# Hybrid decoder step: the three products of a weight tile as three passes over its sixteen blocks

**Profile.** The page is one execution under the profiler, slowest core; times in us unless marked ns, Lnnn a source line. Parts: engine busy times, 40 slices in busy tenths (PEclk is TensorE's granted clock), DMA queues, the critical chain, the costliest instruction groups (busy, mean ns, idle before and its releaser), DMA issues.

```text
span 1155.6 us, 19677 instructions
## 1 busy us (share of the span) xinstructions
PE 1124.7 (97%) x8166; PEld 1092.8 (95%) x8166; DVE 597.6 (52%) x862; ACT 396.8 (34%) x533; POOL 70.3 (6%) x116
## 2 busy tenths in 40 slices
PE   8999999999999999999999999999999999999993
PEld 6999999988899999999999999999999999999993
DVE  5974444412435767665555557554454455454444
ACT  6633322211234445443333334333333333322230
POOL 0024000000001000000000000000000000022221
PEclk9999999999999999999999999999999999999996
DMA  7556675533444333258888834444555544464432
GB/s 262 204 165 217 217 268 185 172 110 146 157 162 148 110 110 110 73 165 281 270 278 273 270 116 164 164 164 165 170 173 173 176 148 146 146 229 154 145 109 91
DMA packets 63768, 201.81 MB, mean 175 GB/s; under 512 B 6336, under 2 KB 36624, under 8 KB 45264
## 3 DMA queue, kind: packets, MB, share of 16 engines
q1 hardware_dynamic: 58352, 185.64, 47.1%
q0 software_dynamic: 2464, 10.94, 2.8%
q10 hardware_dynamic: 2880, 4.20, 1.0%
HBM read 193.53 MB, written 11.41 MB: 177 GB/s over the span
## 4 chain that ended last, share of the span: by engine, by line
PE 93%; DMA 2%; DVE 2%; issue 1%; ACT 0%; SPq 0%; POOL 0%; DVEq 0%; ACTq 0%; POOLq 0%
PE bank L1039 27%; PE bank L1041 27%; PE bank L1040 27%; PE bank L1128 3%; DMA raw<-in_stream 1%; DMA y_t<-in_x_t 1%; DVE y_out L1022 1%; PE bank L1232 1%; PE bank L1148 1%; DVE h_lo L675 0%; PE bank L1169 0%; PE bank L1225 0%; PE bank L1247 0%; DVE w_lo L648 0%; PE bank L1147 0%
## 5 line engine op out<-in xcount | busy, mean ns | idle before, releaser
L1039 PE MATMUL bank<-h_hi,w_hi 128*128 128x320 f32 x1568 | 491.2, 313 | 2.3 <-DVE w_lo L648 2.1
L1041 PE MATMUL bank<-h_hi,w_lo 128*128 128x320 f32 x1568 | 485.2, 309 | 0.0
L1040 PE MATMUL bank<-h_lo,w_hi 128*128 128x320 f32 x1568 | 485.1, 309 | 0.0
L448 ACT ACTIVATE w_hi<-raw 128x2048 fp32r<-128x2048 f32 x138 | 264.4, 1916 | 629.5 <-PE bank L1041 574.0
L648 DVE TENSOR_TENSOR w_lo<-raw,w_hi 128x2048 fp32r<-128x2048 f32 x138 | 321.0, 2326 | 164.6 <-ACT w_hi L448 164.6
L1039 PEld LDWEIGHTS bank<-h_hi,w_hi 128*128 128x128 f32 x1568 | 295.0, 188 | 7.4 <-issue 4.4
L1040 PEld LDWEIGHTS bank<-h_lo,w_hi 128*128 128x128 f32 x1568 | 295.1, 188 | 0.5
L1041 PEld LDWEIGHTS bank<-h_hi,w_lo 128*128 128x128 f32 x1568 | 294.9, 188 | 0.0
L1039 PE MATMUL bank<-oz_hi,w_hi 128*128 128x320 f32 x256 | 79.0, 309 | 1.8 <-issue 1.8
L1039 PE MATMUL bank<-mrg_hi,w_hi 128*128 128x320 f32 x256 | 79.1, 309 | 1.0 <-DVE w_lo L648 1.0
L1040 PE MATMUL bank<-oz_lo,w_hi 128*128 128x320 f32 x256 | 79.0, 309 | 0.0
(11 more groups left out here) (282 smaller groups left out, 1060.3 us busy)
## 6 DMA issues: line engine op xcount, KB each, us to landing
raw<-in_stream SPq DMA_DIRECT2D x142, 1024.0 KB, 5.0
cmp_t<-in_cmp_pages SPq DMA_DIRECT2D x32, 128.0 KB, 4.2
kt_moba<-in_moba_k SPq DMA_DIRECT2D x16, 256.0 KB, 5.6
kt_mem<-in_mem_k SPq DMA_DIRECT2D x8, 512.0 KB, 6.7
vs_moba<-in_moba_v SPq DMA_DIRECT2D x16, 256.0 KB
vs_mem<-in_mem_v SPq DMA_DIRECT2D x8, 512.0 KB
out_win_old<-in_cache_win POOLq DMA_DIRECT2D x8, 512.0 KB, 4.0
y_t<-in_x_t POOLq DMA_DIRECT2D x1, 2560.0 KB, 11.4
```

The source lines that it names most:

```text
L448: nc.scalar.activation(w_hi[:, u], raw[:, u], ACT.Copy).then_inc(hi_ready[u], 1)
L1039: nc.tensor.matmul(out[:, 0:n], w_hi[:, u, kb, :], hi[:, kb, :], start=(kb == first), stop=False)
L1040: nc.tensor.matmul(out[:, 0:n], w_hi[:, u, kb, :], lo[:, kb, :], start=False, stop=False)
L1041: mm = nc.tensor.matmul(out[:, 0:n], w_lo[:, u, kb, :], hi[:, kb, :], start=False, stop=(kb == last))
```

**Starting point.**

| | before |
|---|---|
| time, median of 3 runs | 1157.15 us (1155.24 to 1159.67) |
| profiled execution, own time | 1157.37 us |
| its span | 1155.6 us |
| granted TensorE clock, mean | 0.991 |
| PE busy | 1124.7 us (97%), 8166 matmuls |
| VectorE busy | 597.6 us (52%) |
| ScalarE busy | 396.8 us (34%) |
| w_lo subtraction (VectorE), one | 2326 ns |
| w_hi copy (ScalarE), one | 1916 ns |

**Computes.**

```python
def in_projection(x, norm_g, w_in):
    h = rmsnorm(x, norm_g) @ w_in
    return jnp.split(h, ...)
...
def merge_branches(x, o_nsa, z_nsa, o_moba, z_moba, o_mem, z_mem, gate_logits, w_br_nsa, w_br_moba, w_br_mem, w_out):
    branches = jnp.stack([(o_nsa * jax.nn.silu(z_nsa)) @ w_br_nsa,
                          (o_moba * jax.nn.silu(z_moba)) @ w_br_moba,
                          (o_mem * jax.nn.silu(z_mem)) @ w_br_mem], axis=-2)
    gates = jax.nn.sigmoid(gate_logits.reshape(gate_logits.shape[:-1] + (N_BRANCH, D_MODEL)))
    return x + jnp.sum(gates * branches, axis=-2) @ w_out
```

**Patch.**

`part` runs over 48 steps instead of sixteen blocks: first high x high for all sixteen blocks, then high x low for all, then low x high for all. It waits for the high part of the weights (and the bank) at step 0 and for the low part at step 32. PART_A, PART_B and PART_C become the three products, 16 matmuls each, where they were 15, 15 and 18. With three banks, a list names the bank of each block. The first tile of the branch projections waits for the high parts of its activations before the first product and for the low ones before the second. The first tile of the output projection waits for all sixteen high parts of the merged activations before its first product; it used to wait for low parts: fifteen blocks' at its start, the sixteenth's before its last block (the semaphore starts at one, so `KB` is fifteen blocks and `KB + 1` sixteen).

```diff
--- before.py
+++ after.py
@@ -1028,22 +1028,27 @@
             for u in range(2):
                 pe.sem_inc(mm_done[u], 1)
 
-            def part(u, j, hi, lo, n, kbs, out=None, first=0, last=KB - 1, spare=False):
-
-                if kbs[0] == 0:
-                    pe.wait_ge(lo_ready[u], j + 2)
+            STEPS = 3 * KB
+            ALL, PART_A, PART_B, PART_C = range(STEPS), range(0, KB), range(KB, 2 * KB), range(2 * KB, STEPS)
+
+            def part(u, j, hi, lo, n, steps, banks=None, spare=False):
+
+                if steps[0] == 0:
+                    pe.wait_ge(hi_ready[u], j + 1)
                     if not spare:
                         pe.wait_ge(w_free[u], j + 1)
-                out = W[u] if out is None else out
-                for kb in kbs:
-                    nc.tensor.matmul(out[:, 0:n], w_hi[:, u, kb, :], hi[:, kb, :], start=(kb == first), stop=False)
-                    nc.tensor.matmul(out[:, 0:n], w_hi[:, u, kb, :], lo[:, kb, :], start=False, stop=False)
-                    mm = nc.tensor.matmul(out[:, 0:n], w_lo[:, u, kb, :], hi[:, kb, :], start=False, stop=(kb == last))
-                if kbs[-1] == KB - 1:
+                for step in steps:
+                    product, kb = divmod(step, KB)
+                    out, first, last = (W[u], 0, KB - 1) if banks is None else banks[kb]
+                    if step == 2 * KB:
+                        pe.wait_ge(lo_ready[u], j + 2)
+                    mm = nc.tensor.matmul(out[:, 0:n], (w_hi, w_hi, w_lo)[product][:, u, kb, :], (hi, lo, hi)[product][:, kb, :],
+                                          start=(product == 0 and kb == first), stop=(product == 2 and kb == last))
+                if steps[-1] == STEPS - 1:
                     mm.then_inc(mm_done[u], 1)
 
-            ALL, PART_A, PART_B, PART_C = range(KB), range(0, 5), range(5, 10), range(10, KB)
-
+            def whole(bk):
+                return [(bk, 0, KB - 1)] * KB
 
             def turn_value(u, n, blocks):
 
@@ -1075,12 +1080,12 @@
                 nc.tensor.matmul(W[1][:, 0:TOK], w_hi[:, 1, kb, :], h_lo[:, kb, :], start=False, stop=False)
                 mm = nc.tensor.matmul(W[1][:, 0:TOK], w_lo[:, 1, kb, :], h_hi[:, kb, :], start=False, stop=(kb == KB - 1))
             mm.then_inc(mm_done[1], 1)
-            part(0, 1, h_hi, h_lo, TOK, ALL, S0, spare=True)
-            part(1, 1, h_hi, h_lo, TOK, ALL, S1, spare=True)
+            part(0, 1, h_hi, h_lo, TOK, ALL, whole(S0), spare=True)
+            part(1, 1, h_hi, h_lo, TOK, ALL, whole(S1), spare=True)
             pe.wait_ge(x_summed, 5)
             nc.tensor.matmul(P1[:, 0:TOK], ones[:], x_ss[:], start=True, stop=True).then_inc(ss_done, 1)
-            part(0, 2, h_hi, h_lo, TOK, ALL, S2, spare=True)
-            part(1, 2, h_hi, h_lo, TOK, ALL, OB, spare=True)
+            part(0, 2, h_hi, h_lo, TOK, ALL, whole(S2), spare=True)
+            part(1, 2, h_hi, h_lo, TOK, ALL, whole(OB), spare=True)
             for u in range(2):
                 pe.wait_ge(w_free[u], 2)
                 part(u, 3, h_hi, h_lo, TOK, ALL, spare=True)
@@ -1095,7 +1100,7 @@
             pe.wait_ge(lo_m, KB)
             for u in range(2):
                 pe.wait_ge(w_free[u], 3)
-                part(u, J_MEM, m_hi, m_lo, N_MEM, ALL, (S0, S1)[u], spare=True)
+                part(u, J_MEM, m_hi, m_lo, N_MEM, ALL, whole((S0, S1)[u]), spare=True)
             for u in range(2):
                 pe.wait_ge(w_free[u], 5)
                 part(u, J_MEM + 1, m_hi, m_lo, N_MEM, ALL, spare=True)
@@ -1302,20 +1307,24 @@
                 for br in range(2):
                     for u in range(2):
                         part(u, k * 3 + (J_MRG + br), h_hi, h_lo, TOK, ALL)
-                if k == 0:
-                    pe.wait_ge(oz_lo_rdy, HEADS)
-                for u in range(2):
-                    banks = ((S0, S1, S2), (P0, P1, OB))[u]
+                for u in range(2):
+                    b0, b1, b2 = ((S0, S1, S2), (P0, P1, OB))[u]
+                    banks = [(b0, 0, 7)] * 8 + [(b1, 8, 11)] * 4 + [(b2, 12, 15)] * 4
                     j = k * 3 + (J_MRG + 2)
-                    part(u, j, oz_hi, oz_lo, TOK, range(0, 8), banks[0], 0, 7)
-                    part(u, j, oz_hi, oz_lo, TOK, range(8, 12), banks[1], 8, 11)
-                    part(u, j, oz_hi, oz_lo, TOK, range(12, 16), banks[2], 12, 15)
-
-
-            pe.wait_ge(mrg_lo_rdy, KB)
-            part(0, J_OUT, mrg_hi, mrg_lo, TOK, range(0, KB - 1))
+                    if k == 0 and u == 0:
+                        pe.wait_ge(oz_hi_rdy, HEADS)
+                        part(u, j, oz_hi, oz_lo, TOK, PART_A, banks)
+                        pe.wait_ge(oz_lo_rdy, HEADS)
+                        part(u, j, oz_hi, oz_lo, TOK, PART_B, banks)
+                        part(u, j, oz_hi, oz_lo, TOK, PART_C, banks)
+                    else:
+                        part(u, j, oz_hi, oz_lo, TOK, ALL, banks)
+
+            pe.wait_ge(mrg_hi_rdy, KB)
+            part(0, J_OUT, mrg_hi, mrg_lo, TOK, PART_A)
             pe.wait_ge(mrg_lo_rdy, KB + 1)
-            part(0, J_OUT, mrg_hi, mrg_lo, TOK, range(KB - 1, KB))
+            part(0, J_OUT, mrg_hi, mrg_lo, TOK, PART_B)
+            part(0, J_OUT, mrg_hi, mrg_lo, TOK, PART_C)
             part(1, J_OUT, mrg_hi, mrg_lo, TOK, ALL)
             with pe.Fori(1, KB // 2) as k:
                 for u in range(2):
```

**Outcome.** New time over old: 0.9977, so close to no change.

| | before | after |
|---|---|---|
| time, median | 1157.15 us (1154.41 to 1159.67, 15 runs) | 1154.1 us (1152.14 to 1155.73, 15 runs) |
| ratio, 95% interval | | 0.9977 (0.9969 to 0.9984) |
| span of the profiled execution | 1155.6 us | 1152.4 us |
| PE busy | 1124.7 us | 1122.7 us |
| PE waits for w_lo of a streamed tile (L648) | 3.2 us in 2 waits | none |

A forecast was written before the change was run, and what follows sets the result against it. TensorE was taken to bound the kernel, busy 1124.7 of 1155.6 us. Terms -2.3 - 1.7 - 1.9 + 3.1 + 1.7 - 1.2 = -2.3 us gave 1154.8 us from 1157.15, range 1151 to 1158.5.

The forecast's parts named there:

- Reordering is worth nothing in itself: Wherever the change acts: every matmul and weight load is kept, so reordering alone should be worth nothing.
- The wait in the middle of each of some 135 tiles: Strongest way to the slower side: breaks the matmul stream, at an assumed 0.07 us each, 9.5 us, ending at 1164.
- The wait at 302 us: At 302 us TensorE waits for low parts, needed only 32 matmuls into the tile after the change; 2.3 us gained.
- the slow clock behind it: Behind the gap at 302 us the clock fell to 0.52 for 3.2 us; that 1.7 us should go too.
- The wait at 711 us: At 711 us the gap of 1.77 us goes, 1.9 us with the overlap of records; no clock fell behind it.
- The late start of the output projection: First output projection tile needs all sixteen high parts before its first product, so it starts 3.1 us late.
- its slow clock: Behind the output projection's late start, idle time longer than 2.13 us costs the clock: 1.7 us added.
- a later wait of 1.2 us: The later gap of 1.04 us at 1036 us, 1.2 with the overlap, is absorbed by the late start.
- the attention stages: Attention stages shift by one matmul only and show no TensorE waits there to win.

**Why the prediction was right, and where its sizes were off.**

The kernel went from 1157.15 to 1154.1 us; 1154.8 us had been predicted, within half a per cent as forecast. The change let a weight tile start on the high parts and wait for its low part only before the last of its three products. The main cause of the gain is one wait: at 302 us TensorE stood idle for 2.1 us until VectorE had computed the low part of a weight tile whose data had come late. With the new order and the late wait in the eight tiles of that stage alone the kernel took 1154.03 us against 1156.82 us for the kernel before: 2.8 us, where the whole change gives 3.05. In the traces the rest nearly cancels: 2.0 us won at 711 us and 0.8 us in smaller places, against 3.4 us lost at the start of the output projection.

- **Reordering is worth nothing in itself.** This was assumed, and held for the tiles of 320 columns: matmuls start 0.147 us apart in either order. With the new order but the low part waited for at the start of each tile the kernel took 1160.78 us against 1156.82 us for the kernel before. The wait in the middle of each of some 135 tiles, the strongest way to a slower kernel, cost nothing that the trace shows: in the runs of whole tiles the product behind it starts 2.34 to 2.35 us after the one ahead of it, which is what 16 matmuls take.
- **The wait at 302 us, 2.3 us, and the slow clock behind it, 1.7 us.** Between the two profiled executions the kernel gained 3.8 us there. But the clock term was taken from a single execution as if it were fixed. The same gap, 2.1 to 2.2 us of idle time, was followed by a granted clock of 0.52 in the kernel before, 1.00 in the one with the new order and the low part waited for first, and 0.51 after a delay of 1.2 us in the one with the late start of the output projection added to the kernel before. Where the clock held, the place cost 1.5 us less. So this term is paid in some executions only. That fits what the medians showed: 2.8 us for changing that stage alone instead of 4.0, and 1.2 us for filling the gap with matmuls that nobody reads instead of 1.7, though both intervals are about 1 us wide to either side and would not prove it alone.
- **The wait at 711 us, 1.9 us.** It went: the time between the same two VectorE subtractions around it shrank by 2.0 us. It did so in all four profiled executions in which that tile waits for its low part late, and not at all in the three others beside the kernel before; with the low part waited for first the idle 1.77 us were back. TensorE had waited there for VectorE's subtraction, which ended at 711.32 us.
- **The late start of the output projection, 3.1 us, its slow clock, 1.7 us, less a later wait of 1.2 us.** Sum 3.6 us, and the trace gave back 3.4 us. The first output tile now waited for all sixteen blocks of the merged activations, while a tile that goes block by block needs the last one only at its end. This was shown three ways. With this first tile put back to block by block the kernel took 1148.76 us, 5.3 us under the changed one (4.8 had been expected). With the gap kept but filled with matmuls that nobody reads it took 1152.0 us, 2.1 us under it, at full clock. With the new start in the kernel before (and the gap at 711 us removed) it took 1158.34 us against 1157.05 us, where these terms give 1.7 us.
- **What the sum left out: 0.5 us ahead of 302 us and 0.3 us in the attention stages.** Two tile borders, at 59 and 85 us, too short to appear in the list of waits, held 0.2 to 0.3 us each beyond the usual distance of two matmuls, as the low part came just late (58.75 to 59.14 us, 85.18 to 85.59 us). Both are gone. From the first matmul tile of that stretch to its last transposes the trace has 83.4 us before, 82.7 us after, and 84.2 us with the new order and the low part waited for first. Of the gain 0.4 us was lost again between 109 and 122 us. In the attention stages the prediction let the cuts of a tile move by one matmul and put nothing for it; the second cut moves by two, from 30 to 32. The trace moved by 0.3 us between 315 and 711 us; why stays open.

TensorE was busy for 97% of the span, so there was never more to win than its few waits. The terms were of the right kind and partly cancelled: what the change took away (6.6 us) was half returned by one wait that it put in (3.4 us). That the total came so close is in part luck. The two clock terms of 1.7 us have opposite signs, so that the sum hardly depends on them; the one at 302 us is paid in some executions only, which makes the gain smaller, and the 0.8 us that was left out makes it larger. The profiled span and the median agree on the total (-3.2 and -3.05 us).

Whether the clock falls behind the gap of 2.1 us in half of the executions or in most stays open: only profiled executions show it, three of them. That slow stretches come and go is seen in the others too. In the 38 executions of the kernel before that stood beside the experiments, the three with a mean granted clock of 0.989 took 1158.1 to 1159.5 us, and the six with 0.993 or 0.994 took 1154.4 to 1155.5 us.

**What to carry to other kernels.**

An order that delays the use of the operand that comes last hides its latency at no cost seen here, but look at each border by itself: where all blocks of the other operand are produced just in time, a pass over all blocks waits for the last of them, and block by block starts at once. Use the new order where the weights come late and the old one where the activations do; here both together gave 1148.76 us, 8.1 us under the 1156.8 us beside it, where one rule for all tiles gains 3.1 us. Where TensorE must stand idle for some three microseconds, work whose result nobody reads can be worth its instructions: in a gap of 2.9 us it gained 2.1 us, in one of 2.1 us it gained 1.2 us with an interval that reaches zero.

**What was not expected of the hardware.**

- The same idle time does not always cost the clock. The clearest case is the last matmul of the kernel, the same in all eight kernels and behind the same idle 2.43 us. It took 1.43 us, at clock 0.50, in four of the profiled executions (before and after among them), and 0.81 us, at clock 0.97 to 1.00, in the other four; that is 0.6 us of the kernel's time. Here are the changed kernel and the one with the gap at 1017 us filled:

```profile
1134.55 1.43 PE L1333 MATMUL bank<-y_ss,ones 128*128 128x320 f32 x2 [2.43 <-POOL y_ss L435]
...
1133.09 0.81 PE L1336 MATMUL bank<-y_ss,ones 128*128 128x320 f32 x2 [2.43 <-POOL y_ss L435]
```

- The same shows behind the gap at 302 us. After 2.13, 2.17 and 2.14 us of idle time the granted clock was 0.52, 1.00, and 1.00 for 1.2 us and then 0.51. After 2.93 us it fell in all three profiled executions that had that gap; after 1.77 us, behind the gap at 711 us, it was 1.00 in all four that had it. The two levels seen are 2.4 and 1.2 GHz; values between are stretches with a part of each. The Trainium skill, "TensorE: Matmul & The Clock Gate", Part 1, says of a kernel's start that the number of matmuls run at the slow level differs between runs of the same kernel. The traces here show the like behind a gap: a slow stretch read in one trace is a possible cost, not a fixed one.
- The slow stretch differed in cost, too: 1.7 us at the output projection after the change (2.9 us at 0.64 and 3.5 us at 0.81), and with the new start in the kernel before about 3 us, as some 24 matmuls took 6.1 us there at clock 0.50.
- A plain f32 matmul of 128 by 320 columns shows as two records, which start 0.27 us apart, so that it took 0.54 us, against 0.147 us for one of the high and low parts in fp32r.
- Sixteen matmuls of 256 columns took 1.81 us in one place and 1.89 us in another of the same execution, with the clock at 1.00 in both:

```profile
86.59 1.98 PE L1045 MATMUL bank<-m_lo,w_hi 128*128 128x256 f32 x16
88.40 1.98 PE L1045 MATMUL bank<-m_hi,w_lo 128*128 128x256 f32 x16
...
115.52 2.05 PE L1045 MATMUL bank<-m_lo,w_hi 128*128 128x256 f32 x16
117.41 2.05 PE L1045 MATMUL bank<-m_hi,w_lo 128*128 128x256 f32 x16
```

  In these traces the distance stays the same until the next wait. After the change the slower one stood from 108 to 119 us, which is the 0.4 us lost again there; with the low part waited for first it stood from 86 to 108 us, which is the 0.8 us that this kernel lost there. What sets it is not known.
